# Feed-forward down products by seven block products in place of eight

### What is the reference?

```python
D_FF = 2816

def swiglu_ffn(x, w_gate, w_up, w_down):
    return (jax.nn.silu(x @ w_gate) * (x @ w_up)) @ w_down

def second_block(x, ffn1_norm, ffn1_w_gate, ffn1_w_up, ffn1_w_down, mix_norm, w_in,
              q_norm, k_norm, rel_bias, pool_w, pool_scale, w_out,
              ffn2_norm, ffn2_w_gate, ffn2_w_up, ffn2_w_down, final_norm):
    for l in range(DEPTH):
        x = x + 0.5 * swiglu_ffn(rmsnorm(x, ffn1_norm[l]), ffn1_w_gate[l], ffn1_w_up[l], ffn1_w_down[l])
        x = x + hybrid_mixer(rmsnorm(x, mix_norm[l]), w_in[l], q_norm[l], k_norm[l], rel_bias[l],
                             pool_w[l], pool_scale[l], w_out[l])
        x = x + 0.5 * swiglu_ffn(rmsnorm(x, ffn2_norm[l]), ffn2_w_gate[l], ffn2_w_up[l], ffn2_w_down[l])
        x = rmsnorm(x, final_norm[l])
    return x
```

### Which lines change?

The hidden width is now cut into three parts, of 1024, 1024 and 768 columns. For the first two, the down product (512 tokens by 1024 hidden by 1024 outputs) is done as two by two blocks of 256 tokens by 512 hidden and 512 hidden by 512 outputs, with seven block products in place of eight. VectorE makes four sums of weight blocks (T1 to T4) and four sums of hidden blocks (S1 to S4), each then split into high and low as before; the partial results stay in PSUM between products, and VectorE adds them into x as they come, fourteen times in a set. The products use PSUM banks 4 to 7, and the gate of the next part follows right behind them in banks 0 to 3. The third part's down product has six blocks of hidden rows and goes as before. There are two such sets in each of the two layers.

```diff
...
-FCUTS = [(0, 512), (512, 1024), (1024, 1408)]
+FPARTS = [[(0, 512), (512, 1024)], [(1024, 1536), (1536, 2048)], [(2048, 2432), (2432, 2816)]]
+NS = 2
+
+SEVEN = ("P1", "P2", "P6", "P7", "P4", "P5", "P3")
+MADE = {2: "T2", 3: "T3", 4: "T4", 5: "T1"}
+QUARTER = [(0, 0), (0, 0), (0, 1), (1, 1), (1, 0), (1, 1), (0, 1)]
...
+        if p < NS:
+            key = (pre, "s", p)
+            b11, b21 = units(key, wd, r // 128, r // 128 + 8, 0, 512)
+            b12, b22 = units(key, wd, r // 128, r // 128 + 8, 512, 1024)
+            t1, t2, t4 = (Unit(key, None, 4, 512) for _ in range(3))
+            for n, q in (("T1", t1), ("T2", t2), ("T3", b12), ("T4", t4)):
+                q.made = n
+            g0, g1 = units((pre, "g", p + 1, 0), wg, 0, 8, *FPARTS[p + 1][0])
+            plan.extend([b11, b21, t2, b12, t4, t1, b22, g0, g1])
+            loads.extend([b11, b21, b12, b22, g0, g1])
...
+    for p, cuts in enumerate(FPARTS):
+        for cut, (a, b) in enumerate(cuts):
+            for w in "gu":
+                if cut == 0 and (p == 0 or w == "g" and p <= NS):
+                    continue
+                for j, _ in enumerate(dense_steps(S, feed, (pre, w, p, cut), 2, (b - a) // 128)):
+                    if (w, p, cut) == ("g", 0, 1) and j < 4:
+                        S.append(("turn_hidden", pre, order[j], 4 + j))
+                    if p < NS and cut:
+                        for at, step in (("g", 5), ("sum", "S3")), (("g", 6), ("sum_lo", "S3")), (("u", 0), ("made", "T1")), \
+                                (("u", 3), ("made", "T3")), (("u", 4), ("made", "T2")):
+                            if at == (w, j):
+                                S.append((step[0], pre, p, step[1]))
+        if p < NS:
+            schedule_seven(S, feed, pre, p)
...
+def schedule_seven(S, feed, pre, p):
+
+
+    def product(pr, early=()):
+        S.extend(early)
+        u = feed.take((pre, "s", p))
+        for t in range(2):
+            S.append(("seven", pre, p, pr, t, u))
+
+    def add(pr, t):
+        return ("seven_x", pre, p, pr, t)
+
+    def sums(name, w):
+        return (name, pre, p, w)
+
+    gate = dense_steps(S, feed, (pre, "g", p + 1, 0), 2, (FPARTS[p + 1][0][1] - FPARTS[p + 1][0][0]) // 128)
+    n = (FPARTS[p + 1][0][1] - FPARTS[p + 1][0][0]) // 128
+
+    def gates():
+        for _ in range(n):
+            next(gate)
+
+    product(0)
+    S.extend([sums("sum_hi", "S2"), sums("sum_lo", "S2")])
+    product(1, [add(0, 0), add(0, 1)])
+    S.append(sums("made", "T4"))
+    product(2)
+    S.extend([add(2, 0), sums("sum_lo", "A22")])
+    product(3, [add(2, 1)])
+    S.extend([add(3, 0), sums("sum_hi", "S1"), sums("sum", "S4")])
+    product(4, [add(3, 1), sums("sum_lo", "S1")])
+    S.extend([add(4, 0), sums("sum_lo", "S4")])
+    product(5, [add(1, 0), add(1, 1)])
+    S.extend([add(4, 1), add(5, 0)])
+    product(6, [add(5, 1)])
+    S.append(add(6, 0))
+    gates()
+    S.append(add(6, 1))
+    gates()
...
+                u.hi, u.lo = hi[j % 2], lo[j % 2]
+                u.hl_free = at_hl[j] if j < 2 else [U[first + j - 2].done]
...
+        LEFT = [A11, A12, S2, S3, A22, S1, S4]
...
+            def seven(n, p, pr, t, u):
+                q = U[u]
+                b = 4 + t if pr in (1, 5, 6) else 6 + t
+                h, l = (x[:, 0:2048].rearrange("p (k n) -> p k n", k=4) for x in (q.hi, q.lo))
+                xh, xl = LEFT[pr]
+                pe.wait_ge(a_hi, u)
+                pe.wait_ge(v_lo, u)
+                if pr < 2:
+                    taken(b)
+                else:
+                    pe.wait_ge(v_sum, ("x", n, p, {2: 0, 3: 2, 4: 3, 5: 1, 6: 5}[pr], t))
+                c = slice(t * 128, t * 128 + 128)
+                for k in range(4):
+                    left_ready(pe, n, p, pr, k, t)
+                    g = pr in (2, 3, 4, 6)
+                    e.matmul(PS[:, b, :], xh[:, k, c], h[:, k, :], start=k == 0 and not g, stop=False, skip_group_check=g)
+                    e.matmul(PS[:, b, :], xh[:, k, c], l[:, k, :], start=False, stop=False, skip_group_check=g)
+                    x = e.matmul(PS[:, b, :], xl[:, k, c], h[:, k, :], start=False, stop=k == 3, skip_group_check=g)
+                x.then_inc(*p_mm(((n, "s", p), pr, t)))
+                freed[b] = [(v_sum, ("x", n, p, pr, t))]
...
+            def sum_hi(n, p, w):
+                v, (h, _) = SUMS[w]
+                act.wait_ge(v_sum, (w, n, p))
+                if w == "S4":
+                    act.wait_ge(v_sum, ("S3l", n, p))
+                e.copy(h[:, :, :], v).then_inc(*a_sum((w, n, p)))
...
+            def sum_(n, p, w):
+                if w == "S3":
+                    first_rows_ready(n, p)
+                    if p:
+                        dve.wait_ge(p_mm, ((n, "s", p - 1), 6, 1))
+                    e.tensor_tensor(S3f[:, :, :], hA[:, :, 0:256], hA[:, :, 256:512], ALU.subtract).then_inc(*v_sum(("S3", n, p)))
+                else:
+                    for k in range(4, 8):
+                        dve.wait_ge(v_ev, ("h", n, p, k))
+                    dve.wait_ge(v_sum, ("S2", n, p))
+                    e.tensor_tensor(SG4[:, :, 0:256], SG4[:, :, 0:256], hA[:, :, 0:256], ALU.subtract).then_inc(*v_sum(("S4", n, p)))
+
+            def sum_lo(n, p, w):
+                v, (h, l) = SUMS[w]
+                if w == "A22":
+                    dve.wait_ge(a_ev, ("h", n, p, 7))
+                else:
+                    dve.wait_ge(a_sum, (w, n, p))
+                e.tensor_tensor(l[:, :, :], v, h.bitcast(F32) if w == "A22" else h[:, :, :].bitcast(F32),
+                                ALU.subtract).then_inc(*v_sum((w + "l", n, p)))
+
+            def made_(n, p, w):
+                b11, b21, t2, b12, t4, t1, b22 = (U[u].raw[:, :] for u in blocks(n, p))
+                u11, u21, _, u12, _, u1, u22 = blocks(n, p)
+                done = v_made((w, n, p))
+                if w == "T1":
+                    dve.wait_ge(d_w[U[u11].slot], u11)
+                    dve.wait_ge(d_w[U[u12].slot], u12)
+                    if p:
+                        dve.wait_ge(a_hi, made[n, p - 1, "T1"])
+                        dve.wait_ge(v_lo, made[n, p - 1, "T1"])
+                    e.tensor_tensor(t1, b12, b11, ALU.subtract).then_inc(*done)
+                elif w == "T3":
+                    dve.wait_ge(d_w[U[u22].slot], u22)
+                    dve.wait_ge(v_made, ("T1", n, p))
+                    e.tensor_tensor(b12, b22, b12, ALU.subtract).then_inc(*done)
+                elif w == "T2":
+                    dve.wait_ge(v_lo, u11)
+                    dve.wait_ge(v_made, ("T1", n, p))
+                    e.tensor_tensor(t2, b22, t1, ALU.subtract).then_inc(*done)
+                else:
+                    dve.wait_ge(v_lo, u21)
+                    dve.wait_ge(v_made, ("T2", n, p))
+                    e.tensor_tensor(t4, b21, t2, ALU.subtract).then_inc(*done)
+
+            def seven_x(n, p, pr, t):
+                r, c = QUARTER[pr]
+                v = x_sb[:, 2 * r + t, c * 512:c * 512 + 512]
+                dve.wait_ge(p_mm, ((n, "s", p), pr, t))
+                if x_before(n, p, pr, t):
+                    dve.wait_ge(v_sum, x_before(n, p, pr, t))
+                e.scalar_tensor_tensor(out=v, in0=PS[:, 4 + t if pr in (1, 5, 6) else 6 + t, :], scalar=0.5, in1=v, op0=ALU.mult,
+                                       op1=ALU.add).then_inc(*v_sum(("x", n, p, pr, t)))
...
+                    dve.wait_ge(v_sum, ("S3", n, p))
+                    e.tensor_tensor(hA[:, i, 256:512], hA[:, i, 256:512], sg4[i][:, 256:512],
+                                    ALU.add).then_inc(*v_sum(("S1", n, p) if i == 3 else ("S1", n, p, i)))
+                    dve.wait_ge(v_sum, ("S1", n, p) if i == 3 else ("S1", n, p, i))
+                    e.tensor_tensor(hA[:, i, 0:256], hA[:, i, 256:512], hA[:, i, 0:256],
+                                    ALU.subtract).then_inc(*v_sum(("S2", n, p) if i == 3 else ("S2", n, p, i)))
+                    dve.wait_ge(a_ev, ("h", n, p, 4 + i))
+                    e.tensor_tensor(A2l[0][:, i, :], sg4[i][:, 0:256], A2h[:, 0, i, :].bitcast(F32),
+                                    ALU.subtract).then_inc(*v_ev(("h", n, p, 4 + i)))
...
```

More of the change, by code:

```diff
@@ L114, in __init__ @@
         self.key, self.src, self.kc, self.n = key, src, kc, n
-        self.raw = self.hi = self.lo = self.slot = self.done = None
+        self.raw = self.hi = self.lo = self.slot = self.done = self.made = None
+        self.last = False
         self.raw_free, self.hl_free = [], []
@@ L182, in make_plan_moe, with both @@
     return plan
-FCUTS = [(0, 512), (512, 1024), (1024, 1408)]
-def make_plan_ffn(I, pre):
[L189 to L198, removed]
+FPARTS = [[(0, 512), (512, 1024)], [(1024, 1536), (1536, 2048)], [(2048, 2432), (2432, 2816)]]
[3 more added lines that the diff above has]
+QUARTER = [(0, 0), (0, 0), (0, 1), (1, 1), (1, 0), (1, 1), (0, 1)]
+def make_plan_ffn(I, pre):
+    plan, loads = [], []
```

(166 more changed lines are left out.)

53 lines of the change are left out of this document (33 added, 20 removed).

### What did one profiled run look like?

The page is one execution under the profiler, slowest core; times in us unless marked ns, Lnnn a source line. Parts: engine busy times, 40 slices in busy tenths (PEclk is TensorE's granted clock), DMA queues, the critical chain, the costliest instruction groups (busy, mean ns, idle before and its releaser), DMA issues.

```text
span 1852.7 us, 19967 instructions
## 1 busy us (share of the span) xinstructions
PE 1777.7 (96%) x8436; PEld 1293.0 (70%) x8436; DVE 797.6 (43%) x1183; ACT 559.9 (30%) x864; POOL 12.5 (1%) x22
## 2 busy tenths in 40 slices
PE   7999998998999999989899999999989999999998
PEld 6777887874444444434488888887867788888886
DVE  4667874643233332323543233325477433323324
ACT  4556435441111111100332212223345422212222
POOL 0000000000000000000000000000000000000000
PEclk9999999998999999999999999999999999999999
DMA  5222225445899999999822322232310322332231
GB/s 194 92 69 69 91 81 173 182 161 219 364 421 421 421 421 421 421 419 422 340 64 74 125 92 94 87 102 92 114 59 22 111 88 74 103 114 86 82 107 46
DMA packets 93167, 330.59 MB, mean 178 GB/s; under 512 B 6176, under 2 KB 15536, under 8 KB 68368
## 3 DMA queue, kind: packets, MB, share of 16 engines
q1 hardware_dynamic: 88784, 317.81, 45.5%
q0 software_dynamic: 1984, 7.25, 1.1%
q10 hardware_dynamic: 2304, 4.20, 0.6%
HBM read 322.94 MB, written 6.29 MB: 178 GB/s over the span
## 4 chain that ended last, share of the span: by engine, by line
PE 85%; DMA 5%; DVE 5%; ACT 4%; issue 1%; SPq 0%; DVEq 0%; ACTq 0%
PE PS L1346 10%; PE PS L1347 10%; PE PS L1348 10%; PE PS L1246 10%; PE PS L1342 9%; PE PS L1343 8%; PE PS L1344 8%; PE PS L1269 5%; PE PS L1217 2%; PE PS L1218 2%; PE PS L1419 2%; DMA rawz<-in_w_up_experts 2%; PE PS L1279 1%; PE PS L1280 1%; DMA rawx<-in_w_gate_experts 1%; DMA rawx<-in_w_up_experts 1%
## 5 line engine op out<-in xcount | busy, mean ns | idle before, releaser
L2018 DVE TENSOR_TENSOR lo<-raw,hi 128x2048 fp32r<-128x2048 f32 (+2 forms) x130 | 235.7, 1814 | 458.7 <-ACT hi L1638 458.6
L1638 ACT CAST hi<-raw 128x2048 fp32r<-128x2048 f32 (+2 forms) x132 | 201.2, 1529 | 372.2 <-PE PS L1344 231.1
L1346 PE MATMUL PS<-xh_ffn,hi 128*128 128x512 f32 x576 | 225.0, 391 | 0.9 <-DVE sg_ffn L2157 0.9
L1348 PE MATMUL PS<-xh_ffn,lo 128*128 128x512 f32 x576 | 224.2, 389 | 0.0
L1347 PE MATMUL PS<-xl_ffn,hi 128*128 128x512 f32 x576 | 224.1, 389 | 0.0
L1246 PE MATMUL PS<-raw,XG 128*64 128x512 f32 x416 | 140.1, 602 | 5.8 <-DVE YL L1995 2.7
L1342 PE MATMUL PS<-hi,th_ffn 128*128 128x512 f32 x352 | 137.1, 390 | 0.0
L1344 PE MATMUL PS<-hi,tl_ffn 128*128 128x512 f32 x352 | 137.0, 389 | 0.0
L1343 PE MATMUL PS<-lo,th_ffn 128*128 128x512 f32 x352 | 136.9, 389 | 0.0
L1346 PEld LDWEIGHTS PS<-xh_ffn,hi 128*128 128x128 f32 x576 | 108.1, 188 | 23.4 <-issue 1.3
L1348 PEld LDWEIGHTS PS<-xh_ffn,lo 128*128 128x128 f32 x576 | 108.1, 188 | 22.6
(11 more groups left out here) (417 smaller groups left out, 3051.7 us busy)
## 6 DMA issues: line engine op xcount, KB each, us to landing
raw<-in_w_in SPq DMA_DIRECT2D x26, 1024.0 KB, 5.1
raw<-in_w_gate_experts SPq DMA_DIRECT2D x26, 1024.0 KB, 15.4
raw<-in_w_up_experts SPq DMA_DIRECT2D x26, 1024.0 KB, 14.7
rawz<-in_w_up_experts SPq DMA_DIRECT2D x26, 1024.0 KB, 12.4
rawz<-in_w_down_experts SPq DMA_DIRECT2D x26, 1024.0 KB, 13.9
raw<-in_w_down_experts SPq DMA_DIRECT2D x24, 1024.0 KB, 13.3
rawz<-in_w_gate_experts SPq DMA_DIRECT2D x24, 1024.0 KB, 16.0
raw<-in_ffn_w_gate SPq DMA_DIRECT2D x16, 1024.0 KB, 5.2
```

Source lines behind the costliest of these rows:

```text
L1346: e.matmul(o, h[:, kk, c], xh[:, k, :], start=s0, stop=False)
L1348: x = e.matmul(o, l[:, kk, c], xh[:, k, :], start=False, stop=s1)
L1638: e.copy(q.hi[:, a:b], q.raw[:, a:b]).then_inc(*a_hi((u, 0) if part == 0 else u))
L2018: e.tensor_tensor(q.lo[:, a:b], q.raw[:, a:b], q.hi[:, a:b].bitcast(F32), ALU.subtract).then_inc(*v_lo(key))
```

### How long did it take before?

| what | value |
|---|---|
| median of three runs | 1855.31 us |
| the profiled execution's span | 1852.7 us |
| TensorE matmul busy | 1777.7 us (96%) |
| VectorE busy | 797.6 us (43%) |
| ScalarE busy | 559.9 us (30%) |
| down matmuls: lines 1342, 1343, 1344 | 352 each |
| gate and up matmuls: lines 1346, 1347, 1348 | 576 each |

### What was expected?

The prediction took TensorE to set the pace in the feed-forward stages. 96 matmuls fewer, -21.8 us, and 23 us of stalls behind VectorE's queue summed to about +1 us: 1856 us, range 1842 to 1866.

### Faster or slower?

New time over old: 1.0015, so close to no change.

The changed kernel takes 1859.17 us (median of 20 runs, 1857.13 to 1861.88) against 1856.31 us for the kernel before (20 runs, 1854.37 to 1860.84; the first three of them gave the 1855.31 us above). The ratio is 1.0015, with a 95% interval of 1.0008 to 1.0022: 0.15% slower. The prediction was 1856 us, in a range of 1842 to 1866.

What follows compares the result with a forecast made beforehand.

Steps and rivals of the forecast that it cites:

- The gain: Feed-forward down products: 24 matmuls fewer in four places, 96 at 0.227 us, 21.8 us saved, all on TensorE's path.
- a wait for B21's low part before the second product: Each set: B21's low part ends some 8 us after the first product began, which took 5.4; 2.5 us lost.
- one before the sixth: Each set: the second product's adds stand behind S4, T1's split and S4's low part; about 3.2 us lost.
- 23 us said: Both stalls in all four sets together: 4 x 5.7 = 23 us lost.
- The slow case that the prediction itself named: Each handover in the crowded queues costs more than allowed, 8.5 us stall per set: 1867 us; slower by over 0.2%: 0.33.

Runs made afterwards that it cites:

- all four experiments: Against the changed kernel: second product's adds put earlier, 1844.17 us; T2 built later, 1858.37 us; both moved, 1848.63 us; 72 unread matmuls in the gaps, 1855.88 us.

### Why the prediction of 1856 us was right

**The main cause: TensorE's saved time went into waits for VectorE's list.** Seven products in place of eight take 96 matmuls off TensorE's path, at 0.227 us from one to the next: 21.8 us. The changed kernel makes TensorE idle in each of the four sets for 1.43 us before the second block product and for 3.05 us before the sixth, 17.9 us in all. The first wait ends with the low part of B21, the weight block of the second product; the second ends with VectorE's adds that empty the PSUM banks. With VectorE's two adds of the second product's result put ahead of the third product and not of the sixth, and nothing else changed, the profile's second wait fell from 2.89 to 0.49 us and the kernel took 1844.17 us, 0.5% less than the kernel before. Of these 15 us some 10 are the waits; the rest is a loss of TensorE's clock that went with them, told below. And with 72 matmuls that nobody reads put into the two gaps, it took 1855.88 us, no more than the changed kernel's 1859.17: counted from the start of the first product of a set, the second and the sixth began no later.

**The gain was sized rightly.** The prediction priced a matmul by the step between two starts and not by the 389 ns that each is busy; by the latter the gain would have been 37 us. In the first layer, with 48 matmuls fewer (10.9 us by the step), TensorE's busy time fell by 9.7 us over a stretch that came out 0.5 us longer. Most of the missing 1.2 us are the ends of the last matmuls before the four gaps there, which no next matmul covers (0.16 us each), and the slower steps behind the gaps.

**The two waits were where the prediction put them, and a little shorter.** It named a wait for B21's low part before the second product (2.5 us, measured 1.43) and one before the sixth, behind S4, T1's split and S4's low part (3.2 us, measured 3.05): 23 us said, 17.9 measured. The first accounts for 4.3 of these 5 us. B21's low part was done 6.8 us after the first product began (1015.3 to 1022.1), not 8. The last up results cost VectorE 1.85 us each (1014.78 to 1016.63) where about 2 was allowed; three of them stood between T2 and B21's low part, which explains about 0.5 of the 1.2 us, and the prediction has no working that shows the rest. The Trainium skill, "VectorE: DVE Perf Modes", section on the TRN2 errata, gives a float32 sum of two tensors with N columns as (N+151)/0.96 ns, 2291 ns for 2048; an estimate by it for 256 columns is 424 ns. The trace agrees: group means of 2284 to 2292 ns for 2048 columns, a median of 426 for 256.

**What made up the difference was not in the prediction.** Gain and measured waits alone give -21.8 + 17.9 = -3.9 us, yet the kernel was 2.9 us slower by the medians. In the profiled execution the granted clock of TensorE fell to half behind the wait of 2.9 us in two of the four sets. The sixth product, 24 matmuls, then took 7.16 and 8.46 us from its first start to the seventh's, where 24 steps of 0.227 are 5.44: 4.7 us more. With these, the two layers should be 0.8 us longer, and they were 0.9 longer (735.5 after 734.6; in each layer alone the sum is off by 1 us). In the kernel with the gaps filled by unread matmuls that clock stayed whole in the feed-forward layers, and the two layers took 4.5 us less. The rest of the 6.7 us between the two profiled executions lies outside the layers. Between them it is 3.0 us (1286.9 to 1478.3 before, 1288.1 to 1482.5 after); 1.4 of that is the handover from the last down matmul to the mixer's first matmul, 2.56 us in place of 1.20, and all four experiments show 2.57 there. Ahead of them it is 2.1 us. At the end it is 0.7: from the start of the last weight row's first matmul to the end of the span it is 8.9 us after (1850.5 to 1859.4) and 8.2 before (1844.5 to 1852.7). What causes these parts was not taken apart, and how often the clock falls in the executions without a trace is not known.

**Right in the mechanism, near in the number by luck.** The waits were put about 5 us too long, and the half clock that followed one of them, some 5 us in the profiled execution, was put at nothing. The two errors are opposite in sign and left the predicted time 3 us from the measured one. The slow case that the prediction itself named, 1867 us, lies outside its stated range of 1842 to 1866; the runs do not bear it out, since a set waits 4.5 us and not 8.5.

**Order or amount.** For the wait before the sixth product it is order, as the kernel with the two adds put earlier shows. For the one before the second it is amount, as far as two places of T2 in VectorE's list can tell: building T2 2.2 us later shrank that wait from 1.27 to 0.18 us and brought 1.01 us back at the third product, at 1858.37 us with nothing gained. Whether VectorE could be given less to do there, T2 be built still earlier, or ScalarE round B21 ahead of the last up result, was not tried.

### What carries over to other kernels?

Before counting work off the bound engine as time, lay the other engines' lists, in their program order, beside the shortened stages: here each product lasts 5.4 us, and VectorE's share of it, with two split buffers, is 4.8 (a split of 2.29, two adds of 1.28 together, a block sum's split of 1.22). An instruction that only frees a buffer (an add out of PSUM) belongs in the first idle place after its data are ready, not just ahead of the step that needs the buffer. To see whether a gap is set by another engine, put harmless work of known length into it: if what follows the gap begins no later, the bound engine had the time to give away. The start of the next step tells more than the total, which here also fell with the half clock gone.

### What did the runs show of the hardware that was not expected?

A wait of TensorE of 2.9 us can cost more than itself. In the last set of the changed kernel, the granted clock of the stretch behind the wait and of the one after it, and TensorE's timeline at its start:

```profile
1739.33:1745.44 6.11, 6.11 (x14) 4.82 (x15) 3.86 (x4) 0.00 (x0) 0.00 (x0) 0.50 0.36 107
1746.00:1750.00 4.00, 4.00 (x19) 3.31 (x18) 1.13 (x2) 1.48 (x1) 0.00 (x0) 1.00 0.02 4
```

```profile
1739.33 0.77 PE L1465 MATMUL PS<-hi,S1h 128*128 128x512 f32 x1 [2.88 <-DVE x_sb L2286]
1739.89 0.63 PE L1466 MATMUL PS<-lo,S1h 128*128 128x512 f32 x1
1740.32 0.63 PE L1467 MATMUL PS<-hi,S1l 128*128 128x512 f32 x1
```

Fourteen matmuls ran at 1.2 GHz, 0.427 us from one to the next and not 0.227, right after an idle time of 2.88 us, and the product came out 3.0 us longer. One set earlier the clock fell 1.0 us after the restart, for some eight matmuls, and the product was 1.7 us longer; the first matmuls of that product and of the next:

```profile
1607.90 0.47 PE L1465 MATMUL PS<-hi,S1h 128*128 128x512 f32 x1 [2.88 <-DVE x_sb L2286]
...
1615.06 0.39 PE L1465 MATMUL PS<-hi,S4h 128*128 128x512 f32 x1
```

The same wait in the two sets of the first layer left the clock whole: there the sixth product began with a step of 0.30 us and was back at 0.227 within a few matmuls. In the kernel with T2 built later, which has the same wait in all four sets, one of them shows it (7.17 us). With the wait cut to 0.49 us no set does. So such a wait can bring the half clock and need not; what decides it is not shown. The Trainium skill, "TensorE: Matmul & The Clock Gate", Part 1, says that the throttled state is the default and that activity releases it, at 1.2 and 2.4 GHz; the rows agree, with 0.50 behind the idle time and 1.00 after fourteen matmuls. In the kernel with 72 unread matmuls in the gaps the same product is at the full clock, from 1736.40 on:

```profile
1736.40:1741.80 5.40, 5.40 (x24) 4.48 (x25) 3.81 (x4) 0.00 (x0) 0.00 (x0) 1.00 0.27 65
```
